# Gated tiles and late modulation sums in PSUM, and a plan that knows the shared SBUF reads

### What is the reference?

```python
def modulation(cond, w, b):
    m = jax.nn.silu(cond) @ w + b            # w: 1024 x 6144 for each layer
    return jnp.split(m[:, None, :], N_MOD, axis=-1)

def swiglu(h, w_in, w_out):
    gate, up = jnp.split(h @ w_in, 2, axis=-1)
    return (jax.nn.silu(gate) * up) @ w_out

def layer_forward(x, cond, p, h0):
    sh1, sc1, g1, sh2, sc2, g2 = modulation(cond, p['mod_w'], p['mod_b'])
    h = rms_norm(x, p['mix_pre_g']) * (1.0 + sc1) + sh1
    ...
    x = x + g1 * rms_norm(y, p['mix_post_g'])
    h = rms_norm(x, p['ffn_pre_g']) * (1.0 + sc2) + sh2
    x = x + g2 * rms_norm(swiglu(h, p['ffn_w_in'], p['ffn_w_out']), p['ffn_post_g'])
    return x, state
```

### What does the change do?

The product of SiLU and up is written back into the PSUM bank of the up product (for two groups: of A22 or S3), and the high and low parts read it there; the bank is free after the low part instead of after the product. From the 18th modulation tile on, VectorE sums into a whole PSUM bank, ScalarE copies the sum to SBUF, TensorE folds the copy into the same bank, and VectorE takes each tile's result out. That bank is also the norm bank of group 1, so two norms wait for the modulation and the modulation waits once for a norm. The loads of the modulation no longer wait for the pooling windows of group 0, which now wait for tile 43 instead of tile 31. Four output products start early instead of six. The planner has other costs for VectorE and GpSimd, lets only one of them at a time do operations that read SBUF alone, and weighs its chains in another way; the order on every engine follows from it.

```diff
-POOL_CLEAR = {32: 0, 44: 2}
+POOL_CLEAR = {44: 2}
...
-EARLY = {s: 6 if len(groups) == 2 else 4 for s, (layer, b, groups) in enumerate(STEPS)
+EARLY = {s: 4 if len(groups) == 2 else 4 for s, (layer, b, groups) in enumerate(STEPS)
...
-U2, GATE1, BOTH2, GATE2, UP2, U3, UP1 = range(7)
+U2, GATE1, BOTH2, GATE2, U3, UP2, UP1 = range(7)
...
+UP_PRODUCT = {1: A22, 2: S3}
...
+MODS_BEFORE_TURN, TURN_BEFORE_MODS = {(1, 3): 43, (1, 7): 47}, {44: (1, 6)}
...
+MODS_IN_PSUM = 18
...
+SHARED_READS = ("mixed", "lo", "wsplit", "combo", "tsum", "new", "split_lo", "win", "winpart", "plo")
...
 def dve_time(n, psum=False):
-    return 0.17 + n * (0.00105 if psum else 0.0013)
+    return 0.15 + n * 0.00104
...
 def pool_time(n):
-    return 0.35 + n * 0.00212
+    return 0.165 + n * 0.0022
...
+def shared_read(engine, chain, name):
+    return engine == "POOL" or engine == "DVE" and (chain in SHARED_READS or chain[0] in SHARED_READS or name[0] in SHARED_READS)
...
+        op("ACT", "mcopy", ("mcopy", m), act_time(SEG), ("mod", m, QUARTERS - 1))
+        op("PE", "mods", ("fold", m), 0.45, ("mcopy", m))
...
-URGENCY = {"PE": {"main": 1}, "POOL": {"sum": 0, "lo": 0},
+URGENCY = {"PE": {"main": 1}, "POOL": {"sum": 1.5, "lo": 1.5},
...
+            shared = shared_read(*key, name)
+            if shared:
+                start = max(start, free.get("shared", 0.0))
...
+        def hidden_bank(key):
+
+            s, j, g = key
+            return bank[BANK["P", s, j, UP_PRODUCT[g]] if g else BANK["up", s, j]][:, 0:step_width(s, g)]
...
+                    if (g, n) in MODS_BEFORE_TURN:
+                        pe.wait_ge(mod_taken, MOD_TAKE_NO[MODS_BEFORE_TURN[g, n]])
+                    if (g, n) == (1, 7):
+                        pe.wait_ge(t_freed[0], N_TURNS)
...
-                    act.activation(hid_hi[:, j, c0:c0 + t], hid[:, STAGING[key], 0:t], ACT.Copy).then_inc(hid_hi_done, 1)
+                    act.activation(hid_hi[:, j, c0:c0 + t], hidden_bank(key), ACT.Copy).then_inc(hid_hi_done, 1)
...
+                    act.activation(mod_sums_late[:, :, :], bank[MOD_BANK][:, :].rearrange("p (c n) -> p c n", c=2), ACT.Copy
+                                   ).then_inc(mod_copied, 1)
...
-                act.wait_ge(mod_taken, MOD_TAKE_NO[43 if g else 31])
+                act.wait_ge(mod_taken, MOD_TAKE_NO[43])
...
-                    dst = mod_sums(m)[:, c, :]
+                    dst = mod_sums(m)[:, c, :] if m < MODS_IN_PSUM else mod_bank(c)
...
-                        dve.tensor_tensor(hid[:, GSUM_TILE[i], 0:GT], x, bank[BANK["P", s, j, GSUM_WITH[i]]][:, 0:GT], ALU.add
+                        z = bank[BANK["P", s, j, GSUM_WITH[i]]][:, 0:GT]
+                        dve.tensor_tensor(z if i in (UP1, UP2) else hid[:, GSUM_TILE[i], 0:GT], x, z, ALU.add
...
-                    dve.tensor_tensor(h, h, up, ALU.mult).then_inc(hid_ready, 1)
+                    up = hidden_bank(key)
+                    dve.tensor_tensor(up, h, up, ALU.mult).then_inc(hid_ready, 1)
...
-                    dve.tensor_tensor(hid_lo[:, j, c0:c0 + t], hid[:, STAGING[key], 0:t],
+                    dve.tensor_tensor(hid_lo[:, j, c0:c0 + t], hidden_bank(key),
```

More of the change, by code:

```diff
@@ L340 @@
 DIRECT_NO = {u: n for n, u in enumerate(DIRECT_UNITS)}
-U2, GATE1, BOTH2, GATE2, UP2, U3, UP1 = range(7)
+U2, GATE1, BOTH2, GATE2, U3, UP2, UP1 = range(7)
 GSUM_WITH = (S2, A12, S1, S4, S3, S3, A22)
 GSUM_AFTER = (S2, S2, S2, S4, S3, S3, A22)
[L344 to L347, removed]
+GSUM_OF = (None, None, U2, BOTH2, U2, BOTH2, U3)
+GSUM_TILE = (3, 0, 1, 2, 3)
+SILU_TILE = {1: 0, 2: 2}
+UP_PRODUCT = {1: A22, 2: S3}
 OUTS = [key for key in PRODUCTS if key[0] == "out"]
@@ L378, in read_by @@
         u = key[1:3]
+        if key[3] in UP_PRODUCT.values():
+            return [("hidlo", (*u, next(g for g in PAIRED if UP_PRODUCT[g] == key[3])))]
         return [("gsum", u, i) for i in range(7) if GSUM_WITH[i] == key[3]] if key[3] else [("copy", u)]
@@ L381, in read_by @@
         return [("fresh", key) if key in FRESH_NO else ("add", key)]
-    return [{"wout": ("take", *key[1:]), "gate": ("silu", (*key[1:], 0)), "up": ("mul", (*key[1:], 0)),
+    return [{"wout": ("take", *key[1:]), "gate": ("silu", (*key[1:], 0)), "up": ("hidlo", (*key[1:], 0)),
              "pool": ("ptake", *key[1:])}[kind]]
@@ L401, in staging_tiles @@
     for key in HIDS:
-        tiles[key] = 2 * (DIRECT_NO[key[:2]] % 2) if key[:2] in DIRECT_NO else HID_TILE[key[2]]
+        tiles[key] = 2 * (DIRECT_NO[key[:2]] % 2) if key[:2] in DIRECT_NO else SILU_TILE[key[2]]
         before[key] = last.get(tiles[key])
@@ L586, in work @@
             staged = STAGED_BEFORE[key]
-            op("ACT", "silu", ("silu", key), act_time(GT), ("gate", s, j), ("hidlo", staged) if staged else None,
+            op("ACT", "silu", ("silu", key), act_time(GT), ("gate", s, j), ("mul", staged) if staged else None,
                ("acc", NG - 1, 1, KT - 1))
@@ L592, in work @@
         s, j = u
[L593 to L596, removed]
+        free = {GATE2: ("mul", STAGED_BEFORE[s, j, 2])}
+        op("ACT", "copy", ("copy", u), act_time(GT), ("P", s, j, A11), ("mul", STAGED_BEFORE[s, j, 1]))
         for i in range(7):
@@ L600, in work @@
         s, j, g = key
-        op("DVE", "mul", ("mul", key), dve_time(GT, g == 0), ("silu", key), ("up", s, j) if g == 0 else ("gsum", (s, j), UP1 if g == 1 else UP2))
+        op("DVE", "mul", ("mul", key), dve_time(GT, True), ("silu", key), ("up", s, j) if g == 0 else ("gsum", (s, j), UP1 if g == 1 else UP2))
         op("ACT", "hidhi", ("hidhi", key), act_time(GT), ("mul", key), step_end(s - 1) if s else None)
-        op("DVE", "hidlo", ("hidlo", key), dve_time(GT) + 0.1, ("hidhi", key))
+        op("DVE", "hidlo", ("hidlo", key), dve_time(GT, True), ("hidhi", key))
     for key in OUTS:
@@ L613, in work @@
         op("PE", "mods", ("fold", m), 0.6, ("half", ("wout", 0, 0)))
+    op("DVE", "mods", ("mtake", FIRST_SUM), 0.3, ("fold", FIRST_SUM + 1))
     for m in range(FIRST_SUM + 2, N_MODS):
@@ L621, in work @@
                 op("QUEUE", ("mlanded", n), ("mlanded", n), 4.5, ("mload", n))
[L622 to L626, removed]
+            op("DVE", "mods", ("mod", m, k // 2) if k % 2 else ("modpart", m, k), 2 * 0.44, ("raw", MOD_ITEM[m]) if n is None else ("mlanded", n),
+               ("used", *TURN_BEFORE_MODS[m]) if m in TURN_BEFORE_MODS and k == 0 else None)
+        op("ACT", "mcopy", ("mcopy", m), act_time(SEG), ("mod", m, QUARTERS - 1))
+        op("PE", "mods", ("fold", m), 0.45, ("mcopy", m))
+        op("DVE", "mods", ("mtake", m), 1.0 if m in MOD_TAKES else 0.3, ("fold", m))
     def norm(chain, g, n, squares):
@@ L633, in norm @@
                ("inv", *before, INVERSES - 1) if before and m == 1 else None)
-        op("PE", (chain, g), ("sum", g, n), 0.7, ("acc", g, n, KT - 1), ("used", *held) if held else None)
+        op("PE", (chain, g), ("sum", g, n), 0.7, ("acc", g, n, KT - 1), ("used", *held) if held else None,
+           ("mtake", MODS_BEFORE_TURN[g, n]) if (g, n) in MODS_BEFORE_TURN else None,
+           ("turned", 0, N_TURNS - 1) if (g, n) == (1, 7) else None)
         op("ACT", (chain, g), ("root", g, n), ROOT, ("sum", g, n))
@@ L687, in combos @@
             for part in range(COMBO_PARTS):
-                op("DVE", ("tsum", layer), ("tsum", layer, f, part), dve_time(size), *ready, ("up", last, 1) if f == T4 else None)
+                op("DVE", ("tsum", layer), ("tsum", layer, f, part), dve_time(size), *ready, *[("store", g, 1 if layer == 0 else 5) for g in PAIRED if f == T4])
         for f in COMBO_ORDER:
@@ L718, in junction @@
         if g != 1:
-            op("DVE", c, ("pads", g), 0.3, ("win", 1, KT - 1) if g else ("mtake", 31))
+            op("DVE", c, ("pads", g), 0.3, ("win", 1, KT - 1) if g else ("mtake", 43))
         sq = squares("junction", g, 4, lambda m: [("new", g, 3, m)])
@@ L769, in work, with urgency, margin_of @@
     return ops
-URGENCY = {"PE": {"main": 1}, "POOL": {"sum": 0, "lo": 0},
+MARGIN = {"PE": {"main": 0.1, "mods": 1.5}, "POOL": {}, "ACT": {}, "DVE": {}}
+URGENCY = {"PE": {"main": 1}, "POOL": {"sum": 1.5, "lo": 1.5},
            "ACT": {"copy": 0, "silu": 0, "hidhi": 0, "take": 1, "fresh": 1, "wsplit": 1, "mixed": 1, "hi": 1},
            "DVE": {"gsum": 0, "mul": 0, "hidlo": 0, "lo": 1, "wsplit": 1, "mixed": 1, "add": 1, "mods": 3}}
-MARGIN = {"PE": {"main": 0.1, "mods": 1.5}, "POOL": {}, "ACT": {}, "DVE": {}}
+def urgency(engine, chain):
+    return URGENCY.get(engine, {}).get(chain, {"PE": 0, "DVE": 1.4, "POOL": 1.6}.get(engine, 2))
+def margin_of(engine, chain):
+    return MARGIN.get(engine, {}).get(chain, {"PE": 1.5, "QUEUE": 0.0, "SP": 0.5}.get(engine, 0.25))
 def planned():
@@ L788, in planned, with candidates @@
     ready = {}
-    while len(end) < len(ops):
-        best = None
+    def candidates():
         for key, names in chains.items():
@@ L798, in planned @@
                     continue
```

(79 more changed lines are left out.)

7 lines of the change are left out of this document (1 added, 6 removed).

### Where does the old version spend its time?

How to read it: one execution, slowest core, us unless ns; L and a number is a source line. 1 busy time by engine, 2 the same in 40 slices (tenths; PEclk the granted TensorE clock), 3 DMA queues, 4 the chain that set the end, 5 groups by cost and what they waited for, 6 DMA issues and landing times. The chain is left out here.

```text
span 2322.3 us, 34897 instructions
## 1 busy us (share of the span) xinstructions
PE 2186.8 (94%) x12194; PEld 2108.5 (91%) x12194; DVE 1818.4 (78%) x2688; ACT 1052.6 (45%) x1844; POOL 1236.8 (53%) x907
## 2 busy tenths in 40 slices
PE   8999999998999999889898999998998899999996
PEld 4988999998999999888888999998998899999996
DVE  5589765679888579999999986799579995566567
ACT  4587853345622354422233245755664433333333
POOL 3400021447444488555466568746667656675763
PEclk9999999999999999999999999999999999999997
DMA  8322343455455332133333214544543421222123
GB/s 293 128 79 93 111 153 109 141 164 175 125 169 168 118 101 83 55 93 102 119 119 98 89 55 145 163 127 134 167 137 103 135 90 55 73 73 74 55 73 109
DMA packets 299882, 270.04 MB, mean 116 GB/s; under 512 B 7432, under 2 KB 283456, under 8 KB 299200
## 3 DMA queue, kind: packets, MB, share of 16 engines
q1 hardware_dynamic: 241184, 189.50, 26.7%
q10 hardware_dynamic: 56800, 68.88, 9.1%
q0 software_dynamic: 1728, 9.44, 1.0%
HBM read 239.47 MB, written 28.32 MB: 115 GB/s over the span
## 5 line engine op out<-in xcount | busy, mean ns | idle before, releaser
L1286 PE MATMUL bank<-hi,ring 128*128 128x384 f32 (+1 forms) x2736 | 756.1, 342 | 15.9 <-POOL ring L2932 10.3
L2932 POOL TENSOR_TENSOR ring<-raw,ring 128x512 fp32r<-128x512 f32 x386 | 545.3, 1433 | 330.6 <-ACT ring L1935 329.2
L1286 PE MATMUL bank<-hid_hi,ring 128*128 128x384 f32 (+1 forms) x2112 | 564.5, 341 | 39.9 <-DVE hid_lo L2561 15.6
L1286 PE MATMUL bank<-lo,ring 128*128 128x384 f32 (+1 forms) x1632 | 537.6, 343 | 4.7 <-DVE ring L2523 4.7
L1286 PEld LDWEIGHTS bank<-hi,ring 128*128 128x128 f32 x2736 | 508.1, 191 | 20.7 <-issue 17.4
L1935 ACT ACTIVATE ring<-raw 128x512 fp32r<-128x512 f32 x496 | 290.8, 623 | 380.2 <-PE bank L1286 249.0
L1286 PEld LDWEIGHTS bank<-hid_hi,ring 128*128 128x128 f32 x2112 | 388.7, 190 | 52.2 <-issue 43.3
L1286 PE MATMUL bank<-hid_lo,ring 128*128 128x384 f32 (+1 forms) x1056 | 357.1, 338 | 0.0
L1286 PE MATMUL bank<-t_part,ring 128*128 128x384 f32 x1584 | 306.8, 342 | 20.1 <-DVE hid L2537 19.3
L1286 PEld LDWEIGHTS bank<-lo,ring 128*128 128x128 f32 x1632 | 312.2, 192 | 7.1 <-issue 6.1
L1286 PEld LDWEIGHTS bank<-t_part,ring 128*128 128x128 f32 x1584 | 284.0, 193 | 24.8 <-DVE hid L2537 22.9
(11 more groups left out here) (210 smaller groups left out, 3453.4 us busy)
## 6 DMA issues: line engine op xcount, KB each, us to landing
raw<-in_l_ffn_w_in SPq DMA_DIRECT2D x176, 512.0 KB, 5.2
raw<-in_l_ffn_w_out SPq DMA_DIRECT2D x44, 1024.0 KB, 5.0
mod_quarter<-in_l_mod_w ACTq DMA_DIRECT2D x112, 256.0 KB, 2.8
raw<-in_l_mod_w SPq DMA_DIRECT2D x14, 1024.0 KB, 5.2
over_hi<-residual ACTq DMA_DIRECT2D x6, 1536.0 KB, 8.0
raw<-in_l_w_in SPq DMA_DIRECT2D x8, 1024.0 KB, 5.5
mod_stage<-in_l_mod_w SPq DMA_DIRECT2D x6, 1024.0 KB, 12.7
raw<-in_l_w_out SPq DMA_DIRECT2D x6, 1024.0 KB, 6.8
```

The costliest lines, as they stand in the source:

```text
L1286: last = pe.matmul(out, w, x, start=start and n == 0, stop=stop and n == len(steps) - 1)
L2932: pool.tensor_tensor(low, src, high, ALU.subtract).then_inc(seg_lo_pool, 1)
```

### How fast was the old version?

| | |
|---|---|
| median of 3 runs | 2323.5 us (2321.79 to 2328.61) |
| profiled execution, its own time / its span | 2324.07 / 2322.3 us |
| mean granted TensorE clock | 0.976 |
| TensorE matmul busy | 2186.8 us (94%) |
| VectorE busy | 1818.4 us (78%) |
| GpSimd busy | 1236.8 us (53%) |
| ScalarE busy | 1052.6 us (45%) |

### What was expected?

The prediction took TensorE, busy 94% of the span, to bound the kernel: 2323.5 us less 47 of waits and 8 by the clock, plus 12 of new costs, about 2280 us, range 2240 to 2322.

### What happened to the run time?

The edit saved 2.5% of the run time.

The changed kernel takes 2268.0 us (median of 4 runs, 2265.3 to 2268.2), beside 2326.1 us for the kernel before on the same chip: a ratio of 0.9749, with an interval from 0.9728 to 0.9769. The profiled execution took 2268.2 us with a span of 2266.4 us; the mean granted clock was 0.98 (0.976 before).

The account below looks back on a forecast made before the run.

Parts of the forecast that it names:

- This mechanism: VectorE operations with one operand in PSUM are spared the stretching that those with all operands in SBUF suffer.
- The size of VectorE's saving: On VectorE, partial sums, products and subtractions together save some 225 us, mostly not on the path.
- A partial sum: Late modulation on VectorE: 0.37 us instead of 770 ns for 256 columns; 392 of them save about 157 us.
- Products: On VectorE, 88 products of the hidden tile save 0.4 us each, 35 us.
- low parts: On VectorE, 110 subtractions save 0.3 us each, 33 us.
- The step from VectorE's time to TensorE's waits: TensorE's waits behind VectorE, some 95 us in all, were to fall by half, 47 us.
- 8 us of clock: TensorE's lowered granted clock, 0.91 between 1000 and 1200 us, was to give back 8 us.
- new costs of 12 us: Fold behind a ScalarE copy, bank held longer, two fewer early output products, last norm waiting: about 12 us added.
- The way to slower: Twelve modulation tiles before the first group's pooling delay it, TensorE waits 40 us, gain halved: about 2345 us; slower 0.18.

### Why was the prediction right, and what its sum left out?

The prediction was 2280 us, range 2240 to 2322; the time is 2268.0 us, down 58 us against the kernel before on the same chip.

**The main cause.** VectorE operations that read one operand in a PSUM bank are no longer stretched by GpSimd's work (the longest partial sum fell from 1581 to 490 ns), and VectorE's results then come in time for TensorE: its waits for factor sums fell from 25.7 to 15.2 us, for hidden low parts from 15.6 to 3.7 us, and those for modulation sums, 24.0 us, are gone. With both placements taken back to SBUF the kernel took 2332.6 us under the planner's old rules, where it takes 2236.0 us with them: 97 us. Under the new rules, told of the moved reads, the kernel with both in SBUF took 2419.0 us, 151 us more than the changed kernel; taken back one at a time, the modulation sums cost 83 us (2350.8 us, the order kept) and the hidden tile 51 us (2318.7 us, planned anew). This mechanism was forecast.

**The size of VectorE's saving** was well met: some 225 us were forecast and 232 us measured, but not term by term. A partial sum was to take 0.37 us by the time per column of a longer operation; it takes 480 ns, its length without disturbance also in SBUF, so 392 of them saved 117 us instead of 157. Products (34 us) and low parts (33 us) came out as priced. The first products of the modulation tiles and the wider low parts, which moved too, saved 17 us more. The rest, some 30 us, came from operations that were not moved: the low parts of the weights on VectorE, the largest of them, fell from 1159 to 1046 ns, 12.5 us.

**The step from VectorE's time to TensorE's waits** was the weakest: half of some 95 us of waits behind VectorE, 47 us, and 8 us of clock, with no reason given for the half. Measured, these waits fell from about 99 to 59 us, but waits for GpSimd rose from 14 to 28 us, and TensorE's idle time as a whole fell by 27 us. TensorE's busy time for the same 12,194 matmuls fell by 29 us, with the granted clock between 1000 and 1200 us up from 0.91 to 1.00. By the mean granted clock (0.976 over 2322.3 us, then 0.98 over 2266.4 us) some 10 us less were lost to a lowered clock, an estimate; what makes the other 19 us is not shown.

**What failed was a term that was not there.** The prediction listed new costs of 12 us (the fold behind a copy, the bank held longer, fewer early products, the last norm), and gave the new order no cost. The fold waits for no copy in the trace of the changed kernel; waits for the hidden low part fell from 15.6 to 3.7 us in spite of the banks held; all of the change but placements and planner costs about 10 us (2332.6 against 2322.1 us for the kernel before on the same chip). The new planner's rules, in contrast, cost about 30 us: the placements with the old rules gave 2236.0 us. Near 10 us of it is the rule that VectorE and GpSimd never read SBUF at once; without that rule alone the changed kernel took 2254.0 us. So the gain was undersized (55 us forecast, 97 us from the placements under the old rules) and so were the costs (12 us forecast, some 40 us measured). The two errors largely cancelled: that 2280 us came within 12 us of the measured time is in part luck.

**The way to slower** that was named, pooling held up by twelve modulation tiles, half happened: the first windows of group 0 began at 939.5 us instead of 925.2. No cost of this start is seen: under the old rules they began at 1046 us and the kernel, at 2236.0 us, was the fastest of all. The harm came from the other direction: windows were done in one run of 12 us ahead of the factor sums, and TensorE waited 11.9 us. Even this was mostly made up by 1400 us. Most of the planner's loss fell between 1400 and 1800 us, where windows of the other two groups, and later low parts of summed activations, stood ahead of the work that TensorE waited for: there TensorE ran 1921 matmuls, and 2112 with the old rules, and its waits for GpSimd's low parts of the weights and VectorE's additions into `acc` came to 35 us, against 8 us.

### What carries over to other kernels?

Where GpSimd and VectorE both work from SBUF, look at the spread of one form's durations, not at its mean (409 to 1581 ns here): it tells what an operand in PSUM is worth, also for a result that nothing on TensorE produced. Price a change of the order apart from the change of the work, by running each without the other: here the work moved to PSUM brought 97 us and the new order took some 30 us of them. A plan that avoids collisions between two engines can lose more than they cost: the rule against them was a loss of some 10 us here, though VectorE worked less with it (1586.6 us busy, and 1609.5 without). In the trace, work that nobody waited for yet ran ahead of work that frees the bottleneck; look for that first.

### What did the runs show of the hardware?

Partial sums into SBUF took 409 to 1581 ns (median 477), and into a PSUM bank 384 to 490 ns (median 481), with GpSimd busy for about half of the span in both. The rows are of the kernel before, then after (ns min/median/max, first and last start):

```profile
L2212 DVE SCALAR_TENSOR_TENSOR mod_sums_late<-mod_quarter,cond,mod_sums_late x392: 409/477/1581, 459.6 to 1872.9; 128x256 f32<-128x256 f32 x196
...
L2209 DVE TENSOR_SCALAR mod_sums_late<-mod_quarter,cond x56: 339/354/1424, 438.5 to 1849.7; 128x256 f32<-128x256 f32 x56
```

```profile
L2258 DVE SCALAR_TENSOR_TENSOR bank<-mod_quarter,cond,bank x392: 384/481/490, 443.3 to 1791.2; 128x256 f32<-128x256 f32 x196
...
L2255 DVE TENSOR_SCALAR bank<-mod_quarter,cond x56: 476/480/490, 436.4 to 1780.6; 128x256 f32<-128x256 f32 x56
```

The Trainium skill, on its page "SBUF — State Buffer" (section "Who interferes with whom"), says that a VectorE instruction with two SBUF inputs contends with a GpSimd instruction that reads SBUF, and that one with at most one SBUF input outside the two-port modes does not; the trace agrees, with 1581 ns at most for the first kind and 490 ns for the second.

For operations with two tensor inputs it is the read that counts: the low part of the hidden tile writes SBUF in both kernels, and took 542 to 1657 ns with both operands in SBUF and 539 to 567 ns with one of them in a bank.

The first product of each modulation tile has one tensor input and was stretched too: into SBUF it takes 354 ns in the median but up to 1424 ns, into the bank always 476 to 490 ns. Why it is stretched no run here shows. So the bank makes the undisturbed operation slower (56 of them by 126 ns) and the disturbed one much faster. Unexpected: when the plan itself kept the engines apart, with the sums and the hidden tile in SBUF, the partial sum fell to 558 ns on average and VectorE's busy time by 83 us against the same placement under the old rules (1808.3 to 1725.7 us), and the kernel was 86 us slower (2332.6 to 2419.0 us).
